# Token scaling moved behind the transposes of an attention block on eight cores

## The edit

The token tiles are turned as they arrive, unscaled. When a tile's reciprocal roots are ready, one product of them (spread over 128 columns) with the identity matrix puts the root of token t in column t of every partition; ScalarE copies it to `spread`, and VectorE multiplies all four turned banks by it on the way to `xt`. Since `xs` stays unscaled, the attention weights are multiplied by the root of their key token where they are copied out of the transposes. Beside that: the indexer's total goes to the `TURN` bank, and two weight transposes stand ahead of the wait for the masked score; the slot `y_sb1` 2 moves behind the last value slot, the transposes of the second branch's outputs stand between `y_sb1` 2 and 3, and VectorE computes `outputs(1)` ahead of `gated_sb(1)`; the last multiply and the store of the left half go to ScalarE and its queue. The declarations of semaphores are left out.

```diff
@@ -66,12 +66,11 @@
 WITH_V = (dealt([("g2", s) for s in range(4, 8)] + [("g3", s) for s in range(6)], [1, 1, 1, 1, 1, 1, 2, 2]),
-          dealt([("g3", 6), ("g3", 7)] + [("y_sb0", s) for s in range(4)] + [("y_sb1", s) for s in range(3)],
-                [1, 1, 1, 2, 1, 1, 1, 1]))
+          dealt([("g3", 6), ("g3", 7)] + [("y_sb0", s) for s in range(4)] + [("y_sb1", s) for s in range(2)], [1] * 8))
 for k in range(2):
     for s in range(8):
         STREAM += WITH_V[k][s] + [(("v_sb", "v_sa")[k], s)]
-STREAM.append(("y_sb1", 3))
+STREAM += [("y_sb1", 2), ("y_sb1", 3)]
 STREAM += [(f"y_sa{c}", s) for c in range(2) for s in range(4)]
@@ -158,6 +157,8 @@
     score = at("score", [SEQ], F, idx + 8 * K)
+
+    spread = at("spread", [QT, P], F, idx + 8 * K)
     visible = at("visible", [SEQ], F, idx + 10 * K)
...
...
@@ -297,9 +300,8 @@
                 sp.dma_start(dst, src).then_inc(slot_loaded[SLOT_OF[n]], 16)
-            for c in range(2):
-                sp.wait_ge(y_ready, c + 1)
-                sp.dma_start(y[:, BANK * c:BANK * c + BANK], hg[:, c, :]).then_inc(y_stored, 16)
+            sp.wait_ge(y_right_ready, 1)
+            sp.dma_start(y[:, BANK:2 * BANK], hg[:, 1, :]).then_inc(y_stored, 16)
             sp.wait_ge(y_stored, 32)
@@ -343,11 +345,9 @@
 
-            def turned_tokens_lower(kt):
-                for b in range(2):
-                    act.wait_ge(xt_turned, 4 * kt + b + 1)
-                    A(xt[:, 4 * b:4 * b + 4, P * kt:P * kt + P],
-                      bank[3 + b][:, :].rearrange("p (d t) -> p d t", d=4), ACT.Copy).then_inc(xt_lower_ready, 1)
+            def spread_out(kt):
+                act.wait_ge(rstd_spread, kt + 1)
+                A(spread[:, kt, :], TURN[:, P * kt:P * kt + P], ACT.Copy).then_inc(spread_ready, 1)
 
@@ -435,8 +435,8 @@
                 w = TURNED_ROWS[kt]
-                A((a_sb_hi, a_sa_hi)[k][:, KEYS_AT[kt]:KEYS_AT[kt] + w], turned_bank(kt, k)[:, 0:w], ACT.Copy
-                  ).then_inc(a_hi_ready, 1)
+                A((a_sb_hi, a_sa_hi)[k][:, KEYS_AT[kt]:KEYS_AT[kt] + w], turned_bank(kt, k)[:, 0:w], ACT.Copy,
+                  scale=rstd[:, kt:kt + 1]).then_inc(a_hi_ready, 1)
 
@@ -482,9 +482,9 @@
                 square_tokens(kt)
+                spread_out(kt - 1)
                 root_tokens(kt)
-                turned_tokens_lower(kt - 1)
-            turned_tokens_lower(3)
+            spread_out(3)
             index_halves()
@@ -561,6 +561,11 @@
             A(root[:, FIN_COL:FIN_COL + 1], var[:, FIN_COL:FIN_COL + 1], ACT.Sqrt).then_inc(fin_rooted, 1)
+            act.wait_ge(fin_scale, 1)
+            act.wait_ge(hg_ready, 1)
+            A(hg[:, 0, :], hg[:, 0, :], ACT.Copy, scale=rstd[:, FIN_COL:FIN_COL + 1]).then_inc(y_left_ready, 1)
+            act.wait_ge(y_left_ready, 1)
+            act.dma_start(y[:, 0:BANK], hg[:, 0, :]).then_inc(y_stored, 16)
 
@@ -587,15 +592,14 @@
                 reciprocal_root(kt, var_step, 5 * (kt + 1))
-                dve.wait_ge(var_step, 5 * (kt + 2))
-                x = xs[:, kt, :]
-                V.tensor_scalar(x, x, rstd[:, kt:kt + 1], None, ALU.mult).then_inc(xs_ready, 1)
-
-            def turned_tokens_upper(kt):
-                for b in range(2, 4):
+
+            def turned_tokens(kt):
+                dve.wait_ge(spread_ready, kt + 1)
+                for b in range(4):
                     dve.wait_ge(xt_turned, 4 * kt + b + 1)
-                    V.tensor_copy(xt[:, 4 * b:4 * b + 4, P * kt:P * kt + P], bank[3 + b][:, :].rearrange("p (d t) -> p d t", d=4)
-                                  ).then_inc(xt_upper_ready, 1)
+                    V.tensor_tensor(xt[:, 4 * b:4 * b + 4, P * kt:P * kt + P],
+                                    bank[3 + b][:, :].rearrange("p (d t) -> p d t", d=4),
+                                    spread[:, kt, :].unsqueeze(1).broadcast_to([P, 4, P]), ALU.mult).then_inc(xt_ready, 1)
 
@@ -625,12 +629,13 @@
                     c = slice(KEYS_AT[kt], KEYS_AT[kt] + w)
-                    V.tensor_tensor(lo[:, c], turned_bank(kt, k)[:, 0:w], hi[:, c].bitcast(F), ALU.subtract
-                                    ).then_inc(a_ready, 1)
+                    V.scalar_tensor_tensor(lo[:, c], turned_bank(kt, k)[:, 0:w], rstd[:, kt:kt + 1], hi[:, c].bitcast(F),
+                                           ALU.mult, ALU.subtract).then_inc(a_ready, 1)
                 else:
                     dve.wait_ge(a_turned, QT * k + kt + 1)
                     c = slice(KEYS_AT[kt] - SPLIT_KEYS, KEYS_AT[kt] - SPLIT_KEYS + w)
-                    V.tensor_copy((a_sb, a_sa)[k][:, c], turned_bank(kt, k)[:, 0:w]).then_inc(a_ready, 1)
+                    V.tensor_scalar((a_sb, a_sa)[k][:, c], turned_bank(kt, k)[:, 0:w], rstd[:, kt:kt + 1], None, ALU.mult
+                                    ).then_inc(a_ready, 1)
 
@@ -676,7 +681,7 @@
                 dve.wait_ge(score_done, 1)
-                V.tensor_tensor(score[own_rows, :], STEP[0][own_rows, :], visible[own_rows, :], ALU.add
+                V.tensor_tensor(score[own_rows, :], TURN[own_rows, :], visible[own_rows, :], ALU.add
                                 ).then_inc(pick_step, 1)
@@ -765,8 +770,8 @@
                 token_root(kt)
-                turned_tokens_upper(kt - 1)
-            turned_tokens_upper(3)
+                turned_tokens(kt - 1)
+            turned_tokens(3)
             index_gain()
@@ -796,8 +801,8 @@
             gated_sb(0)
+            outputs(1)
             gated_sb(1)
-            outputs(1)
             gated_sa(0)
@@ -806,11 +811,10 @@
             reciprocal_root(FIN_COL, fin_step, 0)
+            fin = slice(FIN_COL, FIN_COL + 1)
+            V.tensor_tensor(rstd[:, fin], inv[:, fin], tmp[:, fin], ALU.mult).then_inc(fin_scale, 1)
             dve.wait_ge(hg_ready, 2)
-            for c in range(2):
-                t = hg[:, c, :]
-                V.tensor_scalar(t, t, inv[:, FIN_COL:FIN_COL + 1], tmp[:, FIN_COL:FIN_COL + 1], ALU.mult,
-                                ALU.mult).then_inc(y_ready, 1)
+            V.tensor_scalar(hg[:, 1, :], hg[:, 1, :], inv[:, fin], tmp[:, fin], ALU.mult, ALU.mult).then_inc(y_right_ready, 1)
 
@@ -857,16 +861,21 @@
             def turn_tokens(kt):
-                pe.wait_ge(xs_ready, kt + 1)
+                pe.wait_ge(x_loaded[kt], 16)
                 if kt == 0:
                     pe.wait_ge(ut_ready, 2)
                 for b in range(4):
                     if kt:
-                        pe.wait_ge(xt_lower_ready if b < 2 else xt_upper_ready, 2 * (kt - 1) + b % 2 + 1)
+                        pe.wait_ge(xt_ready, 4 * (kt - 1) + b + 1)
                     for t in range(4):
                         d = 4 * b + t
                         m = nc.tensor.transpose(bank[3 + b][:, P * t:P * t + P], xs[:, kt, P * d:P * d + P], ident[:, :])
                     m.then_inc(xt_turned, 1)
+
+            def spread_rstd(kt):
+                pe.wait_ge(var_step, 5 * (kt + 2))
+                mm(TURN[:, P * kt:P * kt + P], rstd[:, kt:kt + 1].to_broadcast([P, P]), ident[:, :], start=True, stop=True
+                   ).then_inc(rstd_spread, 1)
 
@@ -908,8 +917,7 @@
                 pe.wait_ge(kix_gained, 1)
-                pe.wait_ge(xt_lower_ready, 2 * QT)
-                pe.wait_ge(xt_upper_ready, 2 * QT)
+                pe.wait_ge(xt_ready, 4 * QT)
                 w = kix[:, 0:KEYW].rearrange("p (t e) -> p t e", t=KT)
@@ -945,7 +953,7 @@
                 pe.wait_ge(relu_used, PAIRS)
-                nc.tensor.matmul(STEP[0][own_cols, :], fold[:, 0, :], acc[:, :], start=True, stop=True
+                nc.tensor.matmul(TURN[own_cols, :], fold[:, 0, :], acc[:, :], start=True, stop=True
                                  ).then_inc(score_done, 1)
@@ -1016,6 +1024,7 @@
                 turn_tokens(kt)
+                spread_rstd(kt)
             dense("q_sb", 0)
@@ -1081,9 +1090,9 @@
             pe.wait_ge(sb_w, 3)
-            pe.wait_ge(pick_step, 1)
             turn_weights(0, 0)
             turn_weights(1, 0)
+            pe.wait_ge(pick_step, 1)
             turn("q_sa")
@@ -1107,8 +1116,9 @@
 
+            dense("y_sb1", 2)
+            turn_outputs(1)
             dense("y_sb1", 3)
-            turn_outputs(1)
             for s in range(4):
```

More of the change, by code:

```diff
@@ L221, in build @@
     x_loaded = [sem(f"x_loaded{i}") for i in range(QT)]
-    xs_ready, xt_turned, xt_lower_ready, xt_upper_ready = sem("xs_ready"), sem("xt_turned"), sem("xt_lower_ready"), sem("xt_upper_ready")
+    xt_turned, xt_ready = sem("xt_turned"), sem("xt_ready")
+    rstd_spread, spread_ready = sem("rstd_spread"), sem("spread_ready")
     unit_out, turn_done, turn_free = sem("unit_out"), sem("turn_done"), sem("turn_free")
@@ L242, in build @@
     h_ready, hg_ready, fin_sq = sem("h_ready"), sem("hg_ready"), sem("fin_sq")
-    fin_total, fin_step, fin_rooted, y_ready = sem("fin_total"), sem("fin_step"), sem("fin_rooted"), sem("y_ready")
```

(2 more changed lines are left out.)

## The program it belongs to

```python
def rms_norm(x, g):
    y = x * lax.rsqrt(jnp.mean(x * x, axis=-1, keepdims=True) + RMS_EPS)
    return y * g
...
u = rms_norm(h, norm_gain[layer])
proj = jnp.einsum('bsd,de->bse', u, w_in[layer])
o_sb = stick_breaking_attention(q_sb, k_sb, v_sb)              # causal weights from q.k, then times v
o_sa = indexed_sparse_attention(q_sa, k_sa, v_sa, q_ix, k_ix, w_ix)  # top 128 keys by the indexer, softmax, times v
y_sb = jnp.einsum('bse,ed->bsd', o_sb * silu(z_sb), w_branch_sb[layer])
y_sa = jnp.einsum('bse,ed->bsd', o_sa * silu(z_sa), w_branch_sa[layer])
h = h + jnp.einsum('bsd,de->bse', sigmoid(g_sb) * y_sb + sigmoid(g_sa) * y_sa, w_out[layer])
return rms_norm(h, final_norm_gain)
```

## Baseline

| what | value |
|---|---|
| time, median of 3 runs | 472.76 us (472.08 to 474.96) |
| profiled execution, its own time | 470.29 us |
| its span, slowest core (cores 464.6 to 468.7) | 468.7 us |
| TensorE busy with matmuls | 435.1 us, 93% |
| VectorE / ScalarE busy | 80.2 / 115.5 us |
| read from HBM | 148.51 MB, 318 GB/s over the span |
| wait of TensorE for the scaled token tiles (DVE xs L592) | 10.1 us in 3 waits |
| first of the two last multiplies (DVE hg L812), on the chain of waits | 0.55 us |

### Its profile

One profiled execution on the slowest core, in us unless ns is written; L12 is line 12 of the kernel. 1 busy time (PEld: TensorE's weight loads), 2 busy tenths in 40 slices (PEclk: granted clock), 3 DMA queues, 4 the chain that ended last, 5 costly groups with the idle time before them and its releaser, 6 DMA issues.

```text
span 468.7 us, 6556 instructions; the slowest of 8 cores (464.6 to 468.7 us)
## 1 busy us (share of the span) xinstructions
PE 435.1 (93%) x2536; PEld 245.7 (52%) x2536; DVE 80.2 (17%) x158; ACT 115.5 (25%) x187; POOL 5.7 (1%) x16
## 2 busy tenths in 40 slices
PE   1579999999999998999999998999999999989973
PEld 1554345545555433555555556777768777733311
DVE  1660100000000275882101011010000000021012
ACT  3721141222222642322323204221121212102000
POOL 3000000000000000000000000000000000000000
PEclk9989999999999999999999999999999999999997
DMA  7999999999999999999999999998898999899971
GB/s 220 326 345 341 349 344 346 316 336 338 346 350 339 347 342 317 336 346 344 345 348 348 331 327 336 343 345 294 294 318 301 299 304 295 270 310 349 345 278 48
DMA packets 21214, 149.47 MB, mean 319 GB/s; under 512 B 2624, under 2 KB 2624, under 8 KB 3264
## 3 DMA queue, kind: packets, MB, share of 16 engines
q1 hardware_dynamic: 20736, 148.51, 93.9%
q0 software_dynamic: 160, 0.52, 0.4%
q10 hardware_dynamic: 288, 0.01, 0.0%
HBM read 148.51 MB, written 0.52 MB: 318 GB/s over the span
## 4 chain that ended last, share of the span: by engine, by line
PE 83%; DMA 6%; ACT 4%; DVE 3%; issue 3%; DVEq 0%; ACTq 0%; SPq 0%
PE banks L818 76%; DMA raw<-weights 5%; PE banks L887 3%; DMA xres<-x_res 1%; PE banks L868 1%; ACT junk_x L340 1%; PE banks L904 1%; PE banks L856 1%; DVE xs L592 1%; PE banks L1010 0%; ACT p_sa L448 0%; DVE acc L672 0%; ACT L535 0%; ACT L511 0%; ACT p_sb L410 0%
## 5 line engine op out<-in xcount | busy, mean ns | idle before, releaser
L818 PE MATMUL banks<-raw,ut 128*64 128x512 f32 (+1 forms) x600 | 133.1, 579 | 0.0
L818 PEld LDWEIGHTS banks<-raw,ut 128*64 128x64 f32 x600 | 39.4, 137 | 65.5 <-issue 64.0
L818 PE MATMUL banks<-xt,qp 128*128 128x512 f32 (+3 forms) x256 | 73.5, 440 | 0.0
L818 PEld LDWEIGHTS banks<-xt,qp 128*128 128x128 f32 x256 | 42.2, 190 | 31.6 <-issue 22.3
L456 ACT ACTIVATE au<-banks,gain 128x512 f32<-128x512 f32 x32 | 21.6, 687 | 98.0 <-PE banks L818 97.7
L374 ACT ACTIVATE qp<-banks,gain 128x512 f32<-128x512 f32 x32 | 20.3, 684 | 64.2 <-PE banks L887 64.2
L386 ACT ACTIVATE mapped<-banks 128x512 f32<-128x512 f32 x32 | 19.1, 598 | 55.2 <-PE banks L818 55.2
L818 PEld LDWEIGHTS banks<-raw,au 128*64 128x64 f32 x448 | 25.4, 137 | 9.8 <-issue 9.8
L818 PE MATMUL banks<-raw,q 128*64 128x256 f32 x256 | 30.3, 379 | 0.0
L818 PE MATMUL banks<-raw,mix 128*64 128x512 f32 x112 | 26.8, 627 | 3.2 <-DMA raw<-weights 3.2
L818 PE MATMUL banks<-raw,au 128*64 128x128 f32 x448 | 27.1, 273 | 1.4 <-ACT au L456 0.9
(11 more groups left out here) (157 smaller groups left out, 340.9 us busy)
## 6 DMA issues: line engine op xcount, KB each, us to landing
raw<-weights SPq DMA_DIRECT2D x128, 1024.0 KB, 23.5
late<-weights SPq DMA_DIRECT2D x8, 1024.0 KB, 11.0
xs<-x_all SPq DMA_DIRECT2D x4, 1024.0 KB, 12.7
raw<-w_kix SPq DMA_DIRECT2D x1, 640.0 KB, 19.9
xres<-x_res SPq DMA_DIRECT2D x1, 512.0 KB, 5.8
fgain<-fgain_in POOLq DMA_DIRECT2D x2, 256.0 KB, 11.0
y<-hg SPq DMA_DIRECT2D x2, 256.0 KB, 2.4
gain<-gain_in ACTq DMA_DIRECT2D x1, 8.0 KB, 6.0
```

Of the source, the lines that this page charges most:

```text
L818: return nc.tensor.matmul(out, a, b, start=start, stop=stop, skip_group_check=True)
```

## Measured

Run time went up by 1.2%.

The kernel with the change took 478.32 us (median of 6 runs, 477.52 us the lowest) against 472.96 us for the kernel before on the same chip: a ratio of 1.0118, 95% interval 1.0099 to 1.0138, so slower by 1.2%, about 5.6 us. Now and then the cores of one die run at a lower clock for a whole execution (554.28 and 498.27 us here); such executions are left out of every ratio, and of one that was profiled only the undisturbed die is read. The profiled execution took 479.29 us, its slowest core 477.7 us.

What follows compares the result with a forecast made beforehand. TensorE was taken to pace the kernel until weights set the pace near the end. Start +1.2, masked score −0.9, branch output −1.3 and last multiply −0.3 sum to −1.3 us: 471.7 us, range 469.5 to 474.2.

Steps and rivals of the forecast that it cites:

- TensorE paces the kernel: From the first dense slot to the last stretch, TensorE sets the pace; gaps removed or added before that stretch reach the end.
- VectorE stays the limit of the token stage: At the start, VectorE needs 2.76 us per tile instead of 2.66; the indexer's keys begin about 1.2 us later.
- The clock falls in the gaps: At the start, VectorE's chain serialises, each tile 1 us later, TensorE's clock falls: about 476 us; slower by over 1%: 0.05.
- The waits for the masked score (0.9 us) and for the branch output (1.3 us) are removed: Later in the kernel, transposes fill the 0.9 us masked-score wait, and the 1.3 us branch-output wait mostly goes.
- some of it may come back: Near the end, some of the late 1.3 us gain may return as a wait for weights.
- The split of the last multiply saves 0.3 us: At the end, splitting the last multiply saves about 0.3 us of its 0.55 us.

Runs made afterwards that it cites:

- the ordered kernel: The whole change, with ScalarE's root ahead of the copy and TensorE's spread product ahead of that tile's transposes; 469.86 us, ratio 1.0011.
- that part alone: The kernel before with all of the change except the token stage; 469.91 to 470.59 us in three executions, ratio 1.0019.

## Review

### Why the prediction was wrong

The prediction was 471.7 us, 1.3 us less than before; measured were 478.32 us, by the ratio 5.6 us more. The main cause is the order of two engines' queues in the token stage. ScalarE's root of a tile stands behind its copy of the spread roots of the tile before; that copy needs TensorE's spread product, which stands behind that tile's sixteen transposes; and these need the banks that VectorE's products of the tile before that one free. VectorE in turn finishes the root (four small instructions) before it takes up its next products. So each tile goes once round VectorE, TensorE, ScalarE and back to VectorE, and TensorE starts the indexer's keys 7 us late. With the token stage alone put into the kernel before, the time was 6.6 us over it (ratio 1.0144, interval 1.0111 to 1.0178); with the root and the spread product moved ahead in the whole change, same work otherwise, it was 0.4 us over it (1.0011, 0.9997 to 1.0025).

**TensorE paces the kernel, so a gap removed or added ahead of the last stretch reaches the end.** Right for a gap added. With the token stage alone the keys started 6.7 us late in the median of the cores, the output projection 6.8 us late, the last stage took 32.9 us in both kernels, and the time was 6.6 us longer. Not so for a gap removed: with the root and the spread product moved ahead in the whole change, the output projection started 2.4 us earlier than in the kernel before (424.3 against 426.7 us), and the time was no shorter.

**VectorE stays the limit of the token stage, at 2.76 us of products per tile in place of 2.66 us, and the keys start 1.2 us late.** This is the step that failed. VectorE's products were sized a little high (they take 2.49 us per tile), but its queue was taken by itself, as if the root were there when VectorE wanted it. The prediction had the third tile's products end at about 28.9 us and the last ones at 33.4; on the slowest core they ended at 33.9 and 38.9. VectorE, far from being the limit, was idle 2.69 us of the first round, waiting for a root of 0.2 us. With only the root moved ahead of the copy in ScalarE's queue, a round fell from 6.59, 6.31 and 5.01 us to 5.46, 4.99 and 4.03; with the spread product ahead of the transposes as well, to 4.28, 4.02 and 2.40 us. The Trainium skill (Perfetto Trace Analysis, the section on the tensor engine's instruction timeline) states that ScalarE and VectorE take their instructions strictly first in, first out; by that rule a root whose variance is ready still waits for the copy ahead of it, and the trace agrees: variance ready at 21.02 us, root at 23.42, right behind the copy at 23.24.

**The clock falls in the gaps only in the unlikely case.** The prediction named this case, at 1 us per tile and 476 us in all, with a chance of 0.05 for slower by over 1%. It was what happened, but the delay per tile was larger: 6.6 and 6.3 us where 4.3 and 4.0 are possible. The granted clock was 0.79 between 16 and 32 us on the slowest core, between 0.55 and 0.89 on all eight (1 is 2.4 GHz, 0.5 is 1.2 GHz), where the kernel before had 0.79 to 1.00. The clock made each round longer: the sixteen transposes of the third and of the fourth tile took 3.1 to 3.65 us on all eight cores, and 2.42 us with the two queues put in order. The rows allow an estimate of the shares on the slowest cores. From the first product to the last the three rounds take 17.9 us, and 10.7 in the ordered kernel. Transposes of 2.42 us in place of 3.61, 3.39 and 3.19 would save about 2.9 of these 7.2 us. A round less its transposes is 2.98 and 2.92 us, and 1.81 and 1.61 with the root alone moved ahead: about 2.5 us for the root behind the copy. The rest, about 1.8 us, is the spread product behind the transposes. The low clock came with the waits and left with them, so the order of the queues is behind its share too. The Trainium skill (TensorE: Matmul & The Clock Gate, the section on oscillation) describes a matmul loop that waits for a transfer once per tile and starts every tile at the reduced clock. The rows here agree, with a wait for VectorE in the transfer's place: on the slowest core the granted clock was 0.53, 0.54 and 0.63 during the transposes of the second, third and fourth tile.

**The waits for the masked score (0.9 us) and for the branch output (1.3 us) are removed.** Right as to TensorE: from the keys to the output projection it takes 391.7 us with that part alone and 393.5 us without. Wrong as to the end: with that part alone the kernel was not 0.5% faster, but as fast as before or 0.2% slower (1.0019, 0.9998 to 1.0040). In the last stage the weight stream sets the pace: TensorE waited 4.3 us for weights there, and 2.1 with the token stage alone on the same chip. The prediction had allowed that some of it may come back; all of it did. The new slot order adds to it: one 1 MB slot is used up later by TensorE while the ring is full, so its successor is asked for later. In the kernel with both queues put in order, the old slot order made the last weight packet end 1.1 us earlier and the time 1.1 us less (intervals of 0.9981 to 1.0018 and 1.0006 to 1.0040 to the kernel before; the old order was the faster in 87% of the pairs of executions). That the slot order is the whole reason for the lost gain is not shown.

**The split of the last multiply saves 0.3 us.** Wrong in size. From the product of the last sums of squares to the end it takes 6.0 us with the change and 6.1 us without, in the median of the cores; on another chip it was 5.9 us both without the split (the token stage alone) and with it (both queues put in order). The chain of waits has an additional step of VectorE (0.17 us) and ScalarE's multiply takes 0.72 us where VectorE's took 0.55:

```profile
473.80 0.17 DVE rstd L815
...
474.11 0.72 ACT hg L566
```

The store from ScalarE's queue brings nothing visible either; the Trainium skill (Trainium Kernel Development and Optimization, Key Constraints) says that DMAs of the different queues share the same 16 engines and that more issuing engines save only issue time, and these times agree.

### What to carry to other kernels

When work moves between engines, write down all queues side by side and look for a loop through them: an instruction of 0.2 us that stands behind a wait on another engine can cost more than all work that was moved. In a queue, put what the next round needs (the root) ahead of what closes the last one (the copy), and a small product ahead of the transposes that wait for banks. A gap that is closed ahead of a stage set by the weight stream may gain nothing, as here, where TensorE came to the output projection 2.4 us earlier and the time stayed; so look at when the ring's slots come free. A reordering that frees one of them later can cost (about 1 us here).

### What the runs showed of the hardware

The cost of a gap can land behind it. With ScalarE's root moved ahead of its copy and nothing else changed, the keys started 5.6 us earlier than with the whole change, but the 32 products of the keys took 8.79 us instead of 7.09, since the half clock was granted during part of them (granted clock 0.81 while they ran, on all eight cores, and 1.00 with the spread product moved ahead too, where they took 7.09). TensorE had waited 2.55 us just before them; in the whole change it waited 1.7 to 2.5 us there, and they took 7.09 us at 1.00 on all eight cores. The way from the keys to the indexer's total was 1.7 us longer on all eight cores for that. Against the kernel before this kernel has 1.5 us of a late start (34.7 against 33.2 us) and 1.7 us of clock, less the 1.8 us of the closed gaps, and a last stage that is 3.3 us longer. That is 4.7 us between the profiled executions; the timed difference is 3.9 us.

The record of the granted clock is not complete. With the token stage alone one core shows 1.00 between 16 and 32 us, though its transposes took 3.65 us per tile there as on cores that show 0.50. The durations are the surer sign.

The time of one and the same kernel differs between chips by more than the late gaps are worth: the median of the kernel before was 469.44 us on one and 472.60 us on another. So times are compared by ratios taken on one chip, and starts and lengths of stages from different chips are to be compared with care.
